# Prompt units of x first, and a first conv tile made unit by unit, in a hybrid decoder layer on 8 cores

## The edit

The units of x come in the order prompt 0 to 15, sample, halo, and so do their buffers, which no longer share space with the conv output (six x buffers in place of four, four for the normalised units in place of two, two more for the squares). The identity is loaded as f32 on the SyncE queue and cast by ScalarE. Tile 0 holds four halo columns (132), of which it makes the first two prompt outputs; tile 1 starts at its third output and needs nothing carried in. In blocks 0 and 1 the tiles are taken in the order 1, 2, 3, 4, 0. The items of block 0 on the prompt tiles are made unit by unit (events U: eight matmuls of 128 columns).

```diff
-XU = [SAMPLE, HALO] + list(range(16))
+XU = list(range(16)) + [SAMPLE, HALO]
+NXB, NXN = 6, 4
...
-TILES = [(2048, 128, 130)] + [(t * 512, 512, 512) for t in range(4)]
+TILES = [(2048, 130, 132)] + [(t * 512, 512, 512) for t in range(4)]
...
-ITEMS = [(0, 0), (0, 1), (1, 0), (1, 1)] + [(j, t) for t in range(2, 5) for j in range(PRE_J)]
+ITEMS = [(j, t) for t in (1, 2, 3, 4, 0) for j in range(PRE_J)]
 ITEMS += [(j, t) for j in range(PRE_J, 8) for t in range(5)]
...
+GRAIN = [ITEM[0, t] for t in range(1, 5)]
...
+    for i in range(2):
+        plan += [("W", i), ("N", i), ("Y", i)]
+    plan += [("X", 0), ("W", 2), ("N", 2), ("Y", 2)]
+    grain(0, 0)
+    plan += [("W", 3), ("N", 3), ("Y", 3), ("X", 1)]
+    for e, q in ((0, 1), (1, 0), (1, 1)):
+        grain(e, q)
+    add("X", 2)
+    for e, q in ((0, 2), (1, 2), (2, 0), (2, 1), (2, 2)):
+        grain(e, q)
+    plan += [("W", ch) for ch in range(4, RING)]
+    plan += [("N", 4), ("X", 3)]
+    for q in range(3):
+        grain(3, q)
+    for e in whole(0):
+        grain(e, 3)
+        conv(0, e)
+    plan += [("N", 5), ("Y", 4)]
+    for t in range(1, 5):
+        for e in whole(ITEM[1, t]):
+            conv(ITEM[1, t], e)
+            if e % 2:
+                next_x(4 * t + e // 2)
+        if t < 4:
+            for e in range(3):
+                add("F", ITEM[1, t], e)
+            for q in range(4 * t, 4 * t + 4):
+                if q % 4 >= 2:
+                    next_x(q)
+                if q % 4 < 3:
+                    for e in range(4):
+                        grain(e, q)
+            for e in whole(ITEM[0, t + 1]):
+                grain(e, 4 * t + 3)
+                conv(ITEM[0, t + 1], e)
+    for j in range(PRE_J):
+        for e in whole(ITEM[j, 0]):
+            conv(ITEM[j, 0], e)
...
-        xbuf = [sb("xbuf%d" % i, 80384 + 4096 * i, [128, D]) for i in range(4)]
-        xnb = [sb("xnb%d" % i, 96768 + 2048 * i, [128, D], BF16) for i in range(2)]
+        xbuf = [sb("xbuf%d" % i, 36864 + 4096 * i, [128, D]) for i in range(NXB)]
+        xnb = [sb("xnb%d" % i, 61440 + 2048 * i, [128, D], BF16) for i in range(NXN)]
+        xsq = [sb("xsq%d" % i, (69632, 112640)[i], [128, D], BF16) for i in range(2)]
...
+            e.dma_start(out=idf[:], in_=ident_d).then_inc(d_id, 16)
             load_x(0)
             e.dma_start(out=nwb[:], in_=norm_w.unsqueeze(0).broadcast_to([128, D])).then_inc(d_nw, 16)
-            load_x(1)
+            for i in range(1, 4):
+                load_x(i)
             e.dma_start(out=convw[:], in_=conv_w).then_inc(d_cw, 16)
-            e.dma_start(out=stT[:], in_=state_t).then_inc(d_cw, 16)
-            for i in range(2, NX):
+            e.wait_ge(d_ring[3], 16)
+            load_x(4)
+            load_x(5)
+            e.dma_start(out=stT[:], in_=state_t).then_inc(d_st, 16)
+            for i in range(6, NX):
                 load_x(i)
...
+                elif ev[0] == "U":
+                    _, k, ty, q = ev
+                    if q % 4 == 0:
+                        if k == 0:
+                            e.wait_ge(d_ring[ty], 16)
+                        else:
+                            e.wait_ge((s_cev, s_u, s_g, s_y3)[ty], k)
+                    e.wait_ge(s_xev, q + 1)
+                    c0 = q % 4 * 128
+                    for kk in range(8):
+                        ins = e.matmul(bank(conv_bank(k, ty))[:, c0:c0 + 128], lhsT=ring[ty][:, kk, :],
+                                       rhs=xnT[:, kk, ucol(q)], start=(kk == 0), stop=(kk == 7))
...
             def square_x(i):
-                e.wait_ge(d_x[i % 4], 16 * (i // 4 + 1))
+                e.wait_ge(d_x[i % NXB], 16 * (i // NXB + 1))
                 if i >= 2:
-                    e.wait_ge(s_xtr, i - 1)
-                    e.wait_ge(s_xn, i - 1)
-                    e.wait_ge(s_xrt, i - 1)
-                e.activation(out=xnb[i % 2][:], in_=xbuf[i % 4][:], func=AF.Square, scale=1.0 / 32,
-                             accum_out=ssx[i % 2][:]).then_inc(s_xsq, 1)
+                    e.wait_ge(s_xsq, i - 1)
+                if i >= 4:
+                    e.wait_ge(s_xrt, i - 3)
+                e.activation(out=xsq[i % 2][:], in_=xbuf[i % NXB][:], func=AF.Square, scale=1.0 / 32,
+                             accum_out=ssx[i % 4][:]).then_inc(s_xsq, 1)
...
             def first_tap(k):
...
-                e.scalar_tensor_tensor(out=yv, in0=tap[1], scalar=taps_w(k)[:, j, 1:2], in1=yv, op0=ALU.mult,
-                                       op1=ALU.add).then_inc(s_y1, 1)
+                for tap, yv in taps_of(k):
+                    ins = e.scalar_tensor_tensor(out=yv, in0=tap[1], scalar=taps_w(k)[:, j, 1:2], in1=yv, op0=ALU.mult,
+                                                 op1=ALU.add)
+                ins.then_inc(s_y1, 1)
...
                 if 0 <= old < 32:
-                    e.wait_ge(s_b[old % 4], ITEM[old // 4, 4] + 1)
+                    e.wait_ge(s_b[old % 4], ITEM[old // 4, tile_order(old // 4)[-1]] + 1)
...
                 if ch < 4:
-                    if ch >= 2:
-                        e.wait_ge(s_xn, 1)
-                elif ch < RING:
-                    e.wait_ge(s_xn, 4)
+                    e.wait_ge(d_x[ch], 16)
```

More of the change, by code:

```diff
@@ L27 @@
 TOK = NU * 128
-XU = [SAMPLE, HALO] + list(range(16))
+XU = list(range(16)) + [SAMPLE, HALO]
 NX = len(XU)
+NXB, NXN = 6, 4
 QU = [SAMPLE] + list(range(16))
-QITEMS = [("kv", u) for u in XU] + [("q0", u) for u in QU] + [("q1", u) for u in QU]
+QITEMS = [("kv", u) for u in [SAMPLE, HALO] + list(range(16))] + [("q0", u) for u in QU] + [("q1", u) for u in QU]
 NQ = len(QITEMS)
@@ L50, with tile_order @@
 KINDS = ("c", "h", "zb", "b")
+GRAIN = [ITEM[0, t] for t in range(1, 5)]
+def tile_order(j):
+    return (1, 2, 3, 4, 0) if j < PRE_J else (0, 1, 2, 3, 4)
 STEPS = [(u, gp) for u in [SAMPLE] + list(range(16)) for gp in range(2)]
@@ L87, in conv @@
         add("B", k, e)
-        if k < NB and ITEMS[k][1] == 4 and 4 * ITEMS[k][0] + e not in (26, 27):
+        if k < NB and ITEMS[k][1] == tile_order(ITEMS[k][0])[-1] and 4 * ITEMS[k][0] + e not in (26, 27):
             due.append([2, ("W", 4 * ITEMS[k][0] + e + RING)])
@@ L96, in make_plan, with whole, grain, next_x @@
     todo = steps()
[L97 to L115, removed]
+    def whole(k):
+        for e in range(4):
+            assert next(todo) == (k, e)
+            yield e
+    def grain(e, q):
+        plan.append(("U", ITEM[0, q // 4 + 1], e, q))
+    def next_x(i):
+        add("X", i)
+        if i + 2 < NX:
+            add("N", i + 2)
+        if i + 1 < NX:
+            add("Y", i + 1)
+        if i in (9, 13):
+            add("L", "wq%d" % (i // 4 - 2))
+    for i in range(2):
[28 more added lines that the diff above has]
+                if q % 4 < 3:
+                    for e in range(4):
+                        grain(e, q)
[5 more added lines that the diff above has]
+            conv(ITEM[j, 0], e)
     add("L", "masks")
@@ L238, in build_program @@
     ncs_d = dout("nc_s", [128, 256])
-    BASE = 16512
+    BASE = 16544
     R1 = 145600
@@ L289, in build_program @@
         stT = sb("stT", 108512, [128, 128, 2])
-        ssx = [sb("ssx%d" % i, 109536 + 32 * i, [128, 1]) for i in range(2)]
-        rsx = [sb("rsx%d" % i, 109600 + 32 * i, [128, 1]) for i in range(2)]
+        ssx = [sb("ssx%d" % i, 110048 + 32 * i, [128, 1]) for i in range(4)]
+        rsx = [sb("rsx%d" % i, 110176 + 32 * i, [128, 1]) for i in range(4)]
+        uh = [sb("uh%d" % i, 110304 + 32 * i, [128, 4]) for i in range(2)]
         ssq = [sb("ssq%d" % i, 109664 + 32 * i, [128, 8]) for i in range(2)]
@@ L348, in build_program @@
         d_nw, d_cw, d_const, d_rot, d_id, d_copy = sem("nw_full"), sem("convw_full"), sem("const_full"), sem("rot_full"), sem("id_full"), sem("copied")
-        d_x = [sem("x%d_full" % i) for i in range(4)]
+        d_x = [sem("x%d_full" % i) for i in range(NXB)]
+        d_st, s_id = sem("state_full"), sem("id_cast")
         d_wq = [sem("wqkv%d_full" % i) for i in range(3)]
@@ L385, in ucol, with xcol @@
             return slice(u * 128, (u + 1) * 128)
+        def xcol(u):
+            return slice(EDGE + 2, EDGE + 130) if u == HALO else ucol(u)
         def heads(ap, n):
@@ L400, in n_heads, with first_out @@
             return 4 if QITEMS[n][0] == "kv" else 8
+        def first_out(t):
+            return 2 if t == 1 else 0
         def next_u(k):
@@ L504, in tensor_program @@
         def tensor_program(e):
-            e.wait_ge(d_id, 16)
+            e.wait_ge(s_id, 1)
             for ev in plan:
@@ L513, in tensor_program @@
                     for k in range(8):
-                        ins = e.transpose(out=tp[:, k, :], in_=xnb[i % 2][:, k * 128:(k + 1) * 128], identity=ident[:])
+                        ins = e.transpose(out=tp[:, k, :], in_=xnb[i % NXN][:, k * 128:(k + 1) * 128], identity=ident[:])
                     ins.then_inc(s_xtr, 1)
-                elif ev[0] == "B" and ev[1] < NB:
```

(70 more changed lines are left out.)

65 lines of the change are left out of this document (30 added, 35 removed).

## What the kernel has to compute

```python
xn = _rms_norm(h, norm_w)
p = jnp.einsum('ntd,de->nte', xn, w_in)
q, k, v, z_a, b, c, hc, z_b, g_a, g_b = jnp.split(p, _split_points(), axis=-1)
...
o_a = attend(q, k, v, sinks)
u = jnp.where(valid[None, :, None], c * hc, 0)
u_ext = jnp.concatenate([conv_prefix.astype(u.dtype), u], axis=1)
o_b = b * _causal_conv(u_ext, conv_w)
br_a = jnp.einsum('nte,ed->ntd', o_a * jax.nn.silu(z_a), w_proj_a)
br_b = jnp.einsum('nte,ed->ntd', o_b * jax.nn.silu(z_b), w_proj_b)
mixed = jax.nn.sigmoid(g_a) * br_a + jax.nn.sigmoid(g_b) * br_b
return h + jnp.einsum('ntd,de->nte', mixed, w_out), k, v, u_ext
```

## The kernel as it stood

| | |
|---|---|
| median of 3 runs | 794.55 us (793.15 to 794.91) |
| the profiled execution's own time | 794.82 us |
| span of its slowest core (2) | 793.6 us |
| TensorE busy | 747.6 us (94%) |
| VectorE, ScalarE, GpSimd busy | 478.5, 375.3, 94.5 us |
| TensorE busy in the windows 0 to 30, 30 to 60, 60 to 100 us | 7.8, 25.6, 36.4 us |
| TensorE busy in the window 100 to 120 us | 20.0 us |
| share of TensorE in the chain that ended last | 80% |
| eight matmuls of 512 columns in that chain | 1.73 us |

### Profiler output for the unedited kernel

How to read it: one execution, slowest core, us unless ns; L and a number is a source line. 1 busy time by engine, 2 the same in 40 slices (tenths; PEclk the granted TensorE clock), 3 DMA queues, 4 the chain that set the end, 5 groups by cost and what they waited for, 6 DMA issues and landing times.

```text
span 793.6 us, 15341 instructions; the slowest of 8 cores (782.9 to 793.6 us)
## 1 busy us (share of the span) xinstructions
PE 747.6 (94%) x4804; PEld 383.1 (48%) x4804; DVE 478.5 (60%) x789; ACT 375.3 (47%) x901; POOL 94.5 (12%) x193
## 2 busy tenths in 40 slices
PE   1689999999999999989999999998999999999998
PEld 1344454454444444456555566664444444444443
DVE  1456577987988888765887667767432233323343
ACT  3566545458988988955555545554111111111000
POOL 2312227020101001100000111112111111100000
PEclk9999999999999999999999999999999999999999
DMA  9846761083647937790334645555733349500983
GB/s 192 198 135 132 148 98 38 18 140 65 89 78 104 109 54 105 93 135 9 48 43 67 74 74 74 81 74 83 126 54 54 53 61 201 106 6 31 321 298 146
DMA packets 72623, 79.66 MB, mean 100 GB/s; under 512 B 47648, under 2 KB 48288, under 8 KB 71904
## 3 DMA queue, kind: packets, MB, share of 16 engines
q0 software_dynamic: 17968, 35.32, 31.1%
q1 hardware_dynamic: 54576, 43.37, 23.2%
HBM read 93.78 MB, written 13.51 MB: 135 GB/s over the span
## 4 chain that ended last, share of the span: by engine, by line
PE 80%; DVE 5%; DMA 4%; issue 4%; ACT 4%; SPq 0%; POOL 0%; DVEq 0%; ACTq 0%; POOLq 0%
PE p_pair L677 26%; PE p_pair L537 24%; PE p_pair L554 10%; PE p_pair L694 7%; PE p_pair L597 7%; DMA s_oT<-s_onb 2%; DMA s_xbuf<-xin 2%; PE p_pair L578 2%; PE p_pair L627 2%; PE p_pair L638 1%; ACT s_qb L812 1%; DVE s_xnb L866 1%; PE p_pair L514 1%; DVE s_PT L890 1%; ACT s_ybuf L756 0%
## 5 line engine op out<-in xcount | busy, mean ns | idle before, releaser
L537 PE MATMUL p_pair<-s_xnT,s_ring 128*128 128x512 bf16 (+2 forms) x1280 | 255.6, 353 | 8.1 <-DVE s_gbuf L919 3.2
L537 PEld LDWEIGHTS p_pair<-s_xnT,s_ring 128*128 128x128 bf16 x1280 | 117.0, 100 | 129.5 <-issue 15.0
L677 PE MATMUL p_pair<-s_xnT,s_ring 128*128 128x512 bf16 x512 | 121.0, 379 | 2.0 <-DVE s_sgb L1011 2.0
L554 PE MATMUL p_pair<-s_wqkv,s_xnT 128*128 128x512 bf16 x416 | 98.1, 379 | 0.0
L833 ACT ACTIVATE s_PT<-p_pair 128x1024 bf16<-128x1024 f32 x66 | 67.6, 1024 | 54.4 <-PE p_pair L578 53.3
L677 PEld LDWEIGHTS p_pair<-s_xnT,s_ring 128*128 128x128 bf16 x512 | 49.6, 98 | 59.1 <-issue 2.5
L597 PE MATMUL p_pair<-s_xnT,s_wza 128*128 128x256 bf16 (+1 forms) x576 | 71.2, 269 | 2.3 <-DVE s_za L996 2.3
L1212 POOL DMA_DIRECT2D s_ring<-w_g x64 | 33.9, 538 | 323.4 <-PE p_pair L638 127.0
L812 ACT ACTIVATE s_qb<-s_qr,s_rq 128x64 bf16<-128x64 f32 x272 | 68.6, 335 | 0.3 <-ACT s_rq L804 0.3
L554 PEld LDWEIGHTS p_pair<-s_wqkv,s_xnT 128*128 128x128 bf16 x416 | 40.4, 98 | 47.2
L1011 DVE SCALAR_TENSOR_TENSOR s_sgb<-s_sgb,p_pair 128x512 f32<-128x512 f32 x32 | 22.0, 686 | 67.3 <-PE p_pair L677 67.3
(11 more groups left out here) (114 smaller groups left out, 887.5 us busy)
## 6 DMA issues: line engine op xcount, KB each, us to landing
s_ring<-w_g POOLq DMA_DIRECT2D x64, 256.0 KB, 6.3
s_xbuf<-xin SPq DMA_DIRECT2D x18, 512.0 KB, 7.5
s_xo<-xin SPq DMA_DIRECT2D x17, 512.0 KB, 9.2
y<-s_xo SPq DMA_DIRECT2D x34, 256.0 KB, 5.4
s_ring<-w_b POOLq DMA_DIRECT2D x32, 256.0 KB, 7.1
s_wqkv<-w_qkv POOLq DMA_DIRECT2D x6, 512.0 KB, 8.7
s_wza<-w_za POOLq DMA_DIRECT2D x8, 256.0 KB, 7.9
s_wo<-w_o POOLq DMA_DIRECT2D x2, 1024.0 KB, 14.9
```

Of the source, the lines that this page charges most:

```text
L537: ins = e.matmul(o, lhsT=ring[ch % RING][:, kk, :], rhs=xnT[:, kk, c0:c0 + width], start=(kk == 0), stop=(kk == 7))
L554: ins = e.matmul(bank(Q_BANK[t % 4]), lhsT=xnT[:, k, ucol(u)], rhs=wqkv[w % 2][:, k, :], start=(k == 0), stop=(k == 7))
L677: ins = e.matmul(merge_bank(*ev), lhsT=ring[ch % RING][:, k, :], rhs=(xnT, qT, xnT, obT)[ty][:, k, c0:c0 + 512], start=(k == 0), stop=(k = ...
```

## Forecast, written ahead of the run

TensorE was taken to set the pace, nearly always busy behind 108 us, so early gains should reach the end. 9 + 4 - 1 - 6 = 6 us off 794.5 gave 788.5 us, range 780.5 to 795.5 us.

## On the chip

New time over old: 1.0214, so slower.

The changed kernel takes 809.88 us (median, 809.02 to 810.65) against 794.55 us before. The ratio is 1.0214 with a 95% interval of 1.0197 to 1.0231, so it is slower by 2.1%, where 788.5 us was forecast. Medians are over all executions; ratios and means leave out the few in which the cores of one die ran at a lower granted clock (835 us and more).

A forecast was written before the change was run, and what follows sets the result against it.

The forecast's parts named there:

- About 9 us of early idle time go: Start of the kernel: first conv item runs on single units as weights arrive, winning about 9 us of TensorE idle time.
- Own x buffers and four norm buffers let the norms run ahead: Later TensorE waits: about 4 us of them go, with part of a slow 3.32 us group that followed a pause.
- Four pieces each, 4 x 0.45 against 1.73 us, 1 us in all: Conv groups made unit by unit: 16 groups become four pieces each, costing 1 us in all.
- The join: Start of block 2, near 105 us: TensorE waits 4 to 5 us for chunk 0's reload, 6 us with slow running.
- The way to the other side: Block 2 chunks land one after another, small tiles bound by VectorE and ScalarE: join 15 us, kernel 797 us; slower 0.11.

## Looking back

### Why the prediction was wrong

The forecast was 788.5 us, 6 us faster; the kernel became 15.3 us slower.

**The main cause.** TensorE waits for other engines in the first phase of the changed kernel, because its new order places work directly ahead of what needs it: the eviction of a transposed unit ahead of the 128-column pieces that read it, a square that waits for a transfer ahead of an eviction, and the load of a weight chunk ahead of its group. In the mean of the eight cores the phase (up to the first matmul of the q, k, v projections) ends at 116.8 us where it ended at 104.9 us; that is 11.9 of the 16.7 us by which the mean span grew. It is a sum and not one wait. The edits below were made one on top of the other; a point is 1% of the time before, 0.1 point is 0.8 us, and the mean span is that of the eight cores over the executions of a kernel.

| the kernel | ratio | gain, points | us | mean span | gain, us |
|---|---|---|---|---|---|
| the changed kernel | 1.0214 | | | 803.8 | |
| tiles 2 to 4 of block 0 made whole, and the fourth unit evicted before the fifth is squared | 1.0121 | 0.93 | 7.4 | 794.9 | 8.8 |
| also samples and halo tile of block 0 made one item earlier | 1.0073 | 0.48 | 3.8 | 794.2 | 0.7 |
| also the fifth and sixth x unit asked for without waiting for the fourth weight chunk | 1.0074 | 0.0 | 0 | 794.4 | -0.1 |
| also the norms one unit further ahead | 1.0022 | 0.52 | 4.1 | 790.4 | 3.9 |
| the kernel before | 1 | | | 788.1 | |

The two edits of the first step gave 0.61 points (4.8 us) and 0.38 points (3.0 us) when made alone. The first two steps take the new order back in part, and they give 1.41 of the 2.14 points. The last step takes nothing back: the lead of the norms was the same in the kernel before, so it shows what the new buffers could have won and did not. With all of them the kernel took 794.26 us, 0.2% over the kernel before. The intervals of the ratios reach 0.1 to 0.4 points to each side, so the single shares are less sure than the sum, that of the second step above all.

**"About 9 us of early idle time go."** This is the step that failed most. The idle time of the first 30 us fell by 2.2 us only (21.3 to 19.1 us), and from 30 to 60 us it grew by 4.3 us, so the first 60 us became 2.1 us worse where 9 us were to be won. The times at which things would start were right: the first conv group was put near 15 us and started at 15.9 us, the fourth weight chunk was put near 22 us and landed at 21.2 us. What was wrong is what they win. Taking away the wait of 12.8 us for the identity uncovered one of 11.4 us, at the same place, for the first unit to be loaded and normalised, and then one of 3.5 us for the first weight chunk. In the mean of the eight cores the first transposition started at 11.3 us where it had started at 11.0 us, and the first conv group only 0.6 us earlier: the 12.8 us were those of the one core that waited longest. The transfers are the larger part of that start (6.0 us of the 11.4 us are the load of the first unit), and asking for two x units earlier only moved the delay: the waits for the eviction behind them fell by 1.9 us in the mean, the wait for the first weight chunk grew by 1.2 us, weight chunks landed in 10.0 to 11.7 us instead of 6.3 to 7.1 us, and the time stayed (799.1 and 798.5 us).

**An in-order wait was not seen.** The plan squares the fifth unit before it evicts the fourth. On the slowest core ScalarE stood for 8.29 us for a transfer that TensorE did not need yet, TensorE for 6.16 us (5.2 us in the mean of the eight cores), and the granted clock was 0.66 from 30 to 40 us. With the two swapped alone, the kernel took 806.64 us, some 3 us less; the rest of the wait moved to the next eviction behind that square. This stood in the diff, and the prediction did not follow the order of events on ScalarE.

**"Own x buffers and four norm buffers let the norms run ahead", 4 us.** Wrong. The buffers would allow it, but the plan still lists the square of a unit two places and its scaling one place ahead of its transposition, as before. In the changed kernel the later waits for normalised units did vanish from the profile, but they were covered and not gone: TensorE waited for evictions instead, and with tiles 2 to 4 whole, 7.4 us of them were back from 42 to 108 us, against 5.2 us in the kernel before. With one place more of lead, on top of the other edits of the table, they were gone (6.8 us before that edit) and the kernel went from 798.5 to 794.3 us. The 4 us were there; the change did not take them.

**"Four pieces each, 4 x 0.45 against 1.73 us, 1 us in all."** The matmul time was right: up to the end of the first phase TensorE was busy for 76.5 us against 76.0 us in the mean. What a group covers was left out, a term put at nothing. From 42 to 108 us the small pieces brought six waits of 1.25 us for evictions and three of 2.0 us for VectorE's last steps on the item before, 13.4 us on each core; the work hidden behind a group of 1.73 us is not hidden behind one of 0.45 us. Whole groups on tiles 2 to 4 removed all of them. They gave only 5 us back (6.0 us of mean span), as 7.4 us of waits for normalised units and 2.8 us for evictions appeared, which the others had been covering. The causes overlap: taking one wait away gives back only what does not come up behind it.

**The join, "some 4 to 5 us", with a slow clock 6 us.** Right in mechanism, too large in price. The slot came free 5.0 us ahead of its use and not 3.2 us, as the small tiles themselves waited in between, and the first chunk landed in some 5 us and not in 7.1 us (the fourth in 9.8 us). The waits for weight chunks at the join were 2.2 us in the mean of the cores. The 4.0 us for which TensorE was idle in the 10 us ahead of the first q, k, v matmul (0.0 before) look like the forecast but are to a greater part waits for the last eviction and for VectorE, which the forecast did not have. Making the small tile of block 0 one item earlier brought 3.8 us by ratios and 0.7 us of mean span. No slow spell followed: the granted clock of the slowest core was 1.00 from 106 to 130 us.

**The way to the other side** was named as a join that costs 15 us, with 797 us. The time came out beyond it, and the cost lay mostly ahead of the join.

**What stays open.** Behind the first phase the changed kernel loses 4.9 us in the mean, 2.1 us of idle time and 2.8 us in which TensorE is busy, and no cause is shown for either. With all the edits the first phase even ends 1.0 us earlier than in the kernel before (103.9 and 104.9 us), so the last 0.2% lies behind it. The small tiles now have additional VectorE and ScalarE steps for the halo columns, a candidate that was not tried. Nor was the longer lead tried alone on the changed kernel, or on the kernel before with more buffers. Nor was it tried to leave the tiles in pieces and only move the transpositions further ahead, which would part the six waits for evictions from the three for VectorE.

### What to carry to other kernels

Cutting groups finer lets TensorE start earlier on data that trickles in, but each group also covers the latency of every step that runs beside it; use fine pieces only where data is truly late, and place each transposition and eviction at least one whole group ahead of its use. Before counting a removed wait as won, ask what ends next, and look at more than the slowest core: here the first unit was ready no sooner, in the mean of the cores, than the identity had been, and asking for some loads earlier only made others land later. More buffers did nothing here until the order of the instructions on each in-order engine used them, so read the plan per engine, above all for a wait on a transfer that stands ahead of a step that others need now.

### What the runs showed of the hardware

The eviction of one transposed unit, 128 x 1024 bf16 out of PSUM, takes 1.0 us on ScalarE, and with the hand-over on both sides TensorE stood for 1.25 us, three quarters of a whole 512-column group. Eight matmuls of 128 columns took 0.45 us in a stretch of uninterrupted work and 0.87 us at the start, though the profile gives a granted clock of 1.00 for both. One pause of 5 us cost twice: with the eviction of the fourth unit moved forward, TensorE waited 5.01 us for the eviction of the first c group (s_cbuf) on core 5 of the kernel that also has tiles 2 to 4 whole and the small tile of block 0 made earlier, and the next 16 matmuls of 512 columns took 5.82 us, at a mean granted clock of 0.61, most of it the lower of the two levels of 1.2 and 2.4 GHz:

```profile
36.53 5.82 PE L607 MATMUL p_pair<-s_xnT,s_ring 128*128 128x512 bf16 x16 [5.01 <-ACT s_cbuf L805]
```

Without that pause, in the same kernel with the fifth and sixth x unit asked for earlier, the same 16 took 3.62 us at a granted clock of 1.00:

```profile
32.32 3.62 PE L606 MATMUL p_pair<-s_xnT,s_ring 128*128 128x512 bf16 x16
```

The share of time for which the 16 DMA engines are busy does not say how much they move. From 15 to 30 us it was 0.94 with 136 GB/s on core 5 of the first of these two kernels, and 1.06 with 248 GB/s on core 1 of the second.
